# Modulation columns by a product with a 0/1 selector in place of a transpose and a reduction

**Trace summary.** The page is one execution under the profiler, slowest core; times in us unless marked ns, Lnnn a source line. Parts: engine busy times, 40 slices in busy tenths (PEclk is TensorE's granted clock), DMA queues, the critical chain, the costliest instruction groups (busy, mean ns, idle before and its releaser), DMA issues.

```text
span 2419.7 us, 38547 instructions
## 1 busy us (share of the span) xinstructions
PE 2214.7 (92%) x14514; PEld 1862.4 (77%) x14514; DVE 1392.4 (58%) x2277; ACT 993.3 (41%) x1756; POOL 166.9 (7%) x221
## 2 busy tenths in 40 slices
PE   7997999999878998599997999999897999599998
PEld 3444999999754996488886999999763997488885
DVE  4754443421567654688887443431458654688885
ACT  2433312222440323488885321222450223488883
POOL 0000000000100100011110000001100100011110
PEclk8998999999999998799998999999998999799998
DMA  9994222233401431899992222223501331799992
GB/s 373 344 345 169 72 71 70 92 130 117 161 1 44 168 106 43 314 373 382 379 384 92 70 72 86 87 113 117 184 1 44 134 122 53 299 373 378 385 370 93
DMA packets 71919, 436.18 MB, mean 180 GB/s; under 512 B 9146, under 2 KB 9786, under 8 KB 30763
## 3 DMA queue, kind: packets, MB, share of 16 engines
q1 hardware_dynamic: 45216, 329.27, 35.9%
q0 software_dynamic: 21840, 89.13, 11.2%
q10 hardware_dynamic: 4732, 16.00, 1.8%
HBM read 384.87 MB, written 49.50 MB: 180 GB/s over the span
## 4 chain that ended last, share of the span: by engine, by line
PE 82%; DVE 8%; ACT 3%; issue 2%; DVEq 2%; DMA 2%; ACTq 0%; POOLq 0%; POOL 0%
PE ps L587 38%; PE ps L999 7%; PE ps L1029 7%; PE ps L987 5%; PE ps L1003 4%; PE ps L750 4%; PE ps L673 2%; PE ps L800 1%; PE ps L655 1%; PE ps L619 1%; PE ps L872 1%; PE ps L886 1%; PE ps L945 1%; DVE nb L1726 1%; ACT front L1094 1%
## 5 line engine op out<-in xcount | busy, mean ns | idle before, releaser
L587 PE MATMUL ps<-front_r 128*128 128x320 f32 x5888 | 934.3, 312 | 24.8 <-DVE front_r L1469 10.5
L587 PEld LDWEIGHTS ps<-front_r 128*128 128x128 f32 x5888 | 885.2, 189 | 31.1 <-issue 10.3
L1457 DVE TENSOR_TENSOR front_r<-ring,front_r 128x1024 fp32r<-128x1024 f32 x148 | 181.0, 1224 | 475.0 <-ACT front_r L1094 473.9
L1094 ACT ACTIVATE front_r<-ring 128x1024 fp32r<-128x1024 f32 (+1 forms) x180 | 176.4, 981 | 394.3 <-PE ps L587 291.0
L1094 ACT ACTIVATE back<-ps 128x480 f32<-128x480 f32 (+5 forms) x240 | 112.8, 496 | 437.7 <-PE ps L587 165.8
L999 PE MATMUL ps<-back_r 128*80 128x256 f32 x640 | 171.8, 291 | 0.0
L999 PE MATMUL ps<-back_r,front_r 128*80 128x256 f32 x640 | 164.2, 279 | 0.0
L1894 DVE TENSOR_TENSOR back_r<-front,back_r 128x512 fp32r<-128x512 f32 x208 | 137.6, 687 | 27.3 <-ACT back_r L1094 19.5
L1029 PE MATMUL ps<-back_r,front_r 128*80 128x512 f32 x576 | 149.4, 395 | 0.0
L587 PE MATMUL ps<-back_r,front_r 128*128 128x320 f32 x640 | 147.9, 313 | 0.0
L1094 ACT ACTIVATE back_r<-front 128x512 fp32r<-128x512 f32 x208 | 126.2, 637 | 12.6 <-PE ps L1003 7.0
(11 more groups left out here) (237 smaller groups left out, 3158.8 us busy)
## 6 DMA issues: line engine op xcount, KB each, us to landing
ring<-in_stream SPq DMA_DIRECT2D x186, 1024.0 KB, 6.5
front<-in_stream SPq DMA_DIRECT2D x80, 1024.0 KB, 10.1
back<-in_stream SPq DMA_DIRECT2D x48, 1024.0 KB, 10.0
gates<-back POOLq DMA_DIRECT2D x48, 320.0 KB, 2.4
back<-gates POOLq DMA_DIRECT2D x48, 320.0 KB, 3.3
kspec<-back POOLq DMA_DIRECT2D x20, 512.0 KB, 8.6
front<-kspec POOLq DMA_DIRECT2D x4, 2048.0 KB, 11.5
rows<-front ACTq DMA_DIRECT2D x10, 520.0 KB, 2.7
```

Of the source, the lines that this page charges most:

```text
L587: mm = pe.matmul(tokh(b)[:, c0:c1], w(wp)[:, k, :], src(hp, k)[:, c0:c1], start=first, stop=last)
L1094: return act.activation(o, i, ACT.Copy)
L1457: dve.tensor_tensor(half_dst(u, 1), src, half_dst(u, 0).bitcast(F32), ALU.subtract).then_inc(w_lo, 1)
```

**Old kernel.**

- median of 3 runs: 2415.83 us (2412.36 to 2421.36)
- profiled execution: time, span: 2421.36 us, 2419.7 us
- busy share of the span: PE 92%, PEld 77%, DVE 58%, ACT 41%, POOL 7%
- mean granted TensorE clock: 0.953
- prologue ends: about 216 us

**Task.**

```python
mod = (jax.nn.silu(cond) @ p['mod_w'] + p['mod_b']).reshape(-1, 1, 6 * D)
sh1, sc1, g1, sh2, sc2, g2 = jnp.split(mod, 6, axis=-1)
h = rms_norm(x, p['norm1_w']) * (1 + sc1) + sh1
...                                   # three mixers (Hyena FFT convolution, attention, short convolution)
x = x + g1 * (merged @ p['w_o'])
h2 = rms_norm(x, p['norm2_w']) * (1 + sc2) + sh2
x = x + g2 * expert_choice_moe(h2, ...)
```

**Modification.**

`mod_columns` no longer transposes the 128 x 128 halves of an item's rows. It multiplies each by a 128 x 2 matrix `sel` that has ones at partitions 0, 32, 64, 96 for the first conditioning vector and at 1, 33, 65, 97 for the second. The product is turned and summed over the four groups, 2 columns in place of 128. VectorE's `mod_add` keeps the addition of the bias, which now reads PSUM, and drops the reduction and the drain after it. `sel` takes the place of `ident` among ScalarE's early loads, and `ident` is loaded by GpSimd after `X` and `cfi`.

```diff
-N_CONSTS = 16 * 4
+N_CONSTS = 16 * 5
...
-        colsum = sb("colsum", [P, 2, 2])
+        sel = sb("sel", [P, 2])
...
-            pairs = [(cfi, "cfi"), (onesm, "onesm"), (rope, "rope"), (csi, "csi")]
+            pairs = [(cfi, "cfi"), (ident, "ident"), (onesm, "onesm"), (rope, "rope"), (csi, "csi")]
...
                 if i == 0:
-                    pe.wait_ge(ident_in, 16)
+                    pe.wait_ge(sel_in, 16)
                 for c in range(2):
-                    mm = pe.transpose(ps[:, 7, P * c:P * c + P], mrow[:, i % 4, P * c:P * c + P], ident[:])
+                    mm = pe.matmul(ps[:, 7, 2 * c:2 * c + 2], mrow[:, i % 4, P * c:P * c + P], sel[:],
+                                   start=True, stop=True)
                 mm.then_inc(modcol_ready, 1)
...
-            act.dma_start(ident[:], a["ident"]).then_inc(ident_in, 16)
+            act.dma_start(sel[:], a["sel"]).then_inc(sel_in, 16)
...
                 dve.wait_ge(modcol_ready, i + 1)
-                parts = ps[:, 7, 0:256].rearrange("p (c j x) -> p c x j", c=2, j=4)[:, :, 0:2, :]
-                dve.tensor_reduce(colsum[:], parts, AX.X, ALU.add)
-                settle()
-                dve.tensor_tensor(mod[:, l, n:n + 2, :], colsum[:], vec[:, l, n:n + 2].unsqueeze(2).to_broadcast([P, 2, 2]),
+                dve.tensor_tensor(mod[:, l, n:n + 2, :], ps[:, 7, 0:4].rearrange("p (c g) -> p c g", c=2),
+                                  vec[:, l, n:n + 2].unsqueeze(2).to_broadcast([P, 2, 2]),
                                   ALU.add).then_inc(modcol_read, 1)
...
+    sel = np.zeros((P, 2))
+    for g in range(2):
+        sel[g::32, g] = 1
+    out["sel"] = sel
```

More of the change, by code:

```diff
@@ L241, in build @@
         still_zero = sem("zeros_to_multiply")
-        cond_in, ident_in, x_in, consts = sem("cond_in"), sem("ident_in"), sem("x_in"), sem("consts")
+        cond_in, sel_in, x_in, consts = sem("cond_in"), sem("sel_in"), sem("x_in"), sem("consts")
         tneg_in = sem("tneg_in")
@@ L1954, in _ @@
                 end_phase(dve, l, 2)
-CONSTS = ("ident", "onesm", "zfeat", "tneg", "rope", "csi", "cfi", "cs", "cft", "numbers")
+CONSTS = ("ident", "onesm", "sel", "zfeat", "tneg", "rope", "csi", "cfi", "cs", "cft", "numbers")
 def constants():
```

**Effect.** The kernel now needs 0.64% more time.

The changed kernel takes 2425.77 us, median of 6 runs (2423.65 to 2436.42), against 2414.59 us of the kernel before, median of 6 (2412.36 to 2421.36). The ratio is 1.0064, 95% interval 1.004 to 1.009: 11 us slower, where 4 us had been forecast.

The account below looks back on a forecast made before the run. The prediction took TensorE to bound the prologue: +4.3 us for 27 items, perhaps +1.5 us for earlier ones and -1.9 us from VectorE, about +4 us on 2415.8. It forecast 2419 us, range 2410 to 2427.

Parts of the forecast that it names:

- the price of one item: TensorE in `mod_columns`: four passes take 0.43 us against 0.27 us for the two transposes, 0.16 us more per item.
- that TensorE bounds the prologue: Prologue, 80 to 187 us: TensorE busy for 105.81 of 107 us, the chain of waits running through it nearly without break.
- that the products are four passes: `mod_columns` on TensorE: the new pair of plain fp32 products is four passes with 128x128 weights and two columns.
- that the load and not the columns sets a pass: TensorE's new products: each pass is bound by its weight load, estimated at 0.106 us at full clock.
- the sum: Whole kernel: +4.3 us, perhaps +1.5 us and -1.9 us, about +4 us of 2415.8.
- 1.5 us for the earlier ones: Prologue before 80 us: the pairs there add perhaps 1.5 us, part hidden, with the DMA share at 0.99.
- 1.9 us back from VectorE: `mod_add`: dropping a reduction and a drain saves 0.23 us each, reaching the chain at some eight units, -1.9 us.
- the clock: Whole kernel: more than 12 us either way would need something outside the sum, such as a lower granted clock.
- The way to the other side: Prologue: loads hide behind neighbouring matmuls, pair costs 0.1 us or less, 6 us shorter, 2409 us; chance of faster 0.04.
- The early loads: Start of the kernel: the later load of ident and the smaller one of sel are far from any wait.

**Why the prediction was wrong.**

The kernel took 2425.77 us where it had taken 2414.59 us, 11.2 us more; forecast were 4 us more. The step that failed is the price of one item, what its four passes cost above the two transposes: 0.16 us had been put down, and it is 0.27 us. The main cause of the loss is TensorE's weight loads. The transposes of one modulation item became two plain fp32 products, which are four passes with a full load each. An item is 256 columns of the modulation weights, and two items come in each round of the prologue. On a TensorE that is the bottleneck there, the four passes cost 0.27 us more for each of 48 items, in part absorbed by waits. With nothing changed but the transpose written as a plain fp32 product with the same identity, the kernel took 2423.62 us against 2414.07 us, 9.5 us more; with one such product per item in place of two it took 2413.94 us, and with products of one pass (fp32r) 2415.40 us, both as fast as the kernel before within their intervals. Beside this there is the granted clock: in 11 of the changed kernel's 24 executions on record the mean clock was lower and the time some 12 us longer again, and in the one of them that was profiled the clock stays at 0.50 from 32 to 64 us.

**Right: that TensorE bounds the prologue, that the products are four passes, that the load and not the columns sets a pass.** Four passes of 128 columns in place of two columns, otherwise the changed kernel, keep the same pace, 8.44 us from one spectrum to the next, where the kernel before has 7.90 us. The runs varied the number and the width of the passes; that it is the load that fills a pass is read from the starts of the loads, 0.11 us apart at either width.

**Wrong: the price of an item.** The prediction set four passes at 0.106 us against 0.27 us from the start of the first transpose to the start of the next operation's matmul. The four passes were sized well; what they replace was not. The weight loads of the kernel before, in the timeline of PEld (TensorE's weight loads):

```profile
87.28 0.14 PEld L629 LDWEIGHTS ps<-ident,back 128*128 128x128 f32 x1 [0.41 <-issue]
87.34 0.14 PEld L629 LDWEIGHTS ps<-ident,back 128*128 128x128 f32 x1
87.45 0.30 PEld L655 LDWEIGHTS ps<-back 65*128 65x128 f32 x2
```

and of the changed kernel:

```profile
89.17 0.52 PEld L629 LDWEIGHTS ps<-sel,back 128*128 128x128 f32 x4 [0.41 <-issue]
89.61 0.30 PEld L656 LDWEIGHTS ps<-back 65*128 65x128 f32 x2
```

From the first load to the first load of what follows it is 0.44 us after (89.61 - 89.17), 0.11 per load, as estimated. Before, it was 0.17 us (87.45 - 87.28): the second transpose's load starts 0.06 us behind the first, and the next operation's load 0.11 us behind that, well before its matmul starts at 87.56 us. The 0.27 us held this load already. So four loads were set against matmul starts, and the difference is 0.27 us and not 0.16. A part of it, 0.1 us, does not even show at the item in the chain, but in the operation behind it: the taps of a filter unit take 1.82 us there instead of 1.73. The step of a round with two items shows it whole: (8.44 - 7.90) / 2 = 0.27. With two full loads per item in place of four, by one product or by fp32r, the round took 7.99 us. So about 0.22 us of the 0.27 us are the two added passes, and 0.05 us are the transposes' closer loads.

The Trainium skill, on the page "TensorE: Matmul & The Clock Gate", section "LDWEIGHTS (loading the stationary operand)", gives a load's time in ns as its columns over 1.2, whatever the depth; for 128 columns that makes an estimate of 107 ns. The trace agrees for the plain fp32 products, 0.11 us from load to load. Between the two transposes' loads it shows 0.06 us, and there the measurement decides.

**Wrong with it: the sum.** The prediction had 4.3 us for 27 items at full clock, 1.5 us for the earlier ones and 1.9 us back from VectorE. At 0.27 us the 27 items are 7.3 us, and all 48 are 13 us. TensorE's waits for VectorE's bias step fell from 10.6 to 6.2 us between the two profiles and took up 4.4 us of them, which leaves 8.6. That is near the 8.3 us by which the first row norm, the end of the prologue, starts later (215.4 and 223.8 us), but it is an estimate and no proof: for the plain product with the identity, whose waits are 8.9 us, the same sum gives 11.3 us, and it lost 9.5 us. The first spectrum starts 1.8 us later (75.94 and 77.72 us). That this is near the 1.5 us forecast is partly luck, as the granted clock ahead of it differs from profile to profile: with the selector of 128 columns, and as many loads, the first spectrum starts at 75.53 us. Behind the first spectrum the changed kernel's profile lost 6.5 us, where the forecast had 4.3 us less some part of the 1.9 us. VectorE's shorter step by itself, with the transposes kept and three of the four partial sums left out, gave 1.5 us (2412.57 against 2414.07 us; 0.9994, 0.9984 to 1.0004), near the 1.9 us forecast but not told apart from nothing.

**Put at nothing: the clock.** The prediction named a lower granted clock as what could bring more than 12 us, and gave it no term. Of the changed kernel's 24 executions on record, eleven took 2432.75 to 2439.77 us (median 2437.37 us) with a mean clock of 0.947 to 0.951; the thirteen others took 2423.44 to 2427.29 us (median 2424.90 us) with 0.953 to 0.956. No run of the kernel before, nor of any variant, took more than 2428.43 us. In a profile of a long run the clock falls to 0.50 behind a wait of TensorE for VectorE of 4.25 us and stays there from 32 to 64 us. Its first row norm starts at 232.2 us, 8.4 us later than in the profile of a short run, and the whole takes 9.3 us more. In that short run and in the kernel before the clock is low behind the same wait too, 0.79 and 0.66 from 32 to 40 us, but it is back at 1.00 and 0.98 in the next 8 us, before it falls once more, to 0.60 and 0.59, from 48 to 56 us.

So the loads account for 8.6 to 9.5 us, by the two kernels with four passes of 128 columns. The short runs of the changed kernel lie 10.3 us over the kernel before (2424.90 against 2414.59 us), and whether the 1 to 2 us between are more than scatter is open. The lower clock goes with another 12 us in the long runs. A median of few runs depends on how many of them are long: it was one of the six in the first comparison, 11.2 us over the kernel before, and three of six in the second, 2430.00 against 2414.09 us. That it takes four narrow passes is likely: none of ten runs with four passes of 128 columns was long, and none of twenty with two passes of two columns per item. But these runs are few, and the selector of 128 columns is also a larger early load. Why the clock comes back late in some runs only is open.

**The way to the other side** (the loads hide, the prologue gets 6 us shorter, 2409 us) did not come: the four loads take 0.44 us, and a round got longer by the whole of what they take above the 0.17 us of the two transposes.

**The early loads** (the small selector in place of the identity, the identity later) were rightly left out: with them as in the change and half the passes, the kernel took 2413.94 against 2414.07 us.

**What to carry to other kernels.**

Count the weight loads of a small matmul before its columns: replacing a transpose by a product that sums on the way removed columns, whose number did not count here, and in plain fp32 doubled the loads, which set the pace. Compare what it was and what it will be by one measure, from first load to the next operation's first load. Look at several runs with their granted clock before the size of a change is settled: those of this kernel lie in two groups 12 us apart, and one profile shows only one of them.

**What the runs showed of the hardware.**

- A transpose in fp32 is one record; from the first load of two of them to the next operation's load it is 0.17 us; a plain fp32 product with the same 128x128 data is two records, each with its own load, 0.11 us apart at clock 1.00. One pass with fp32r data also takes 0.11 us per load (100.40 - 100.19 = 0.21 us for two).
- The width of a pass, 2 or 128 columns, changes neither the time of four loads (0.44 and 0.45 us) nor the 8.44 us of the round.
- PE shown as busy does not mean that the clock comes back: it was busy for 8.00 of 8.00 us in four windows in a row at a granted clock of 0.50.
